# Turning the decayed keys: TensorE transposes replaced by 32 by 32 block turns on VectorE and moves within SBUF

**Trace summary.** The page is one execution under the profiler, slowest core; times in us unless marked ns, Lnnn a source line. Parts: engine busy times, 40 slices in busy tenths (PEclk is TensorE's granted clock), DMA queues, the critical chain, the costliest instruction groups (busy, mean ns, idle before and its releaser), DMA issues.

```text
span 684.3 us, 11890 instructions; the slowest of 8 cores (679.3 to 684.3 us)
## 1 busy us (share of the span) xinstructions
PE 672.4 (98%) x4716; PEld 627.6 (92%) x4716; DVE 452.8 (66%) x680; ACT 380.7 (56%) x653; POOL 111.1 (16%) x185
## 2 busy tenths in 40 slices
PE   7899989999999999999999999999999999999998
PEld 7899978888888888888999999999999999999998
DVE  3577844485888786779678787529757666665442
ACT  5879774663466555448596532477675444444331
POOL 1034422222440000004000000000312222221000
PEclk9999999999999999999999999999999999999999
DMA  8829555000027333584443225316557555555660
GB/s 222 271 85 225 125 176 163 1 1 0 16 78 207 101 108 95 152 270 157 130 154 124 93 93 186 128 58 231 172 165 229 190 178 178 181 171 169 188 203 32
DMA packets 34951, 97.62 MB, mean 143 GB/s; under 512 B 3808, under 2 KB 8928, under 8 KB 34336
## 3 DMA queue, kind: packets, MB, share of 16 engines
q1 hardware_dynamic: 34320, 94.76, 44.6%
q0 software_dynamic: 576, 2.10, 1.3%
HBM read 94.46 MB, written 3.18 MB: 143 GB/s over the span
## 4 chain that ended last, share of the span: by engine, by line
PE 90%; DVE 3%; ACT 2%; DMA 2%; issue 1%; POOL 1%; SPq 1%; DVEq 0%; ACTq 0%
PE bank L457 26%; PE bank L459 26%; PE bank L458 26%; PE bank L623 4%; DMA xt<-x_tok 2%; PE bank L608 2%; PE bank L505 2%; PE bank L723 1%; PE bank L763 1%; DVE cum L1300 1%; PE bank L746 1%; DVE wf_lo L1247 1%; SPq L1810 1%; PE bank L732 1%; DVE x_pre_lo L1268 1%
## 5 line engine op out<-in xcount | busy, mean ns | idle before, releaser
L870 ACT ACTIVATE w_hi<-w_raw 128x1024 fp32r<-128x1024 f32 (+1 forms) x108 | 112.0, 1042 | 135.2 <-PE bank L459 105.4
L1253 DVE TENSOR_TENSOR w_lo<-w_raw,w_hi 128x1024 fp32r<-128x1024 f32 (+1 forms) x108 | 129.7, 1204 | 77.9 <-ACT w_hi L870 77.5
L457 PE MATMUL bank<-h_hi,w_hi 128*128 128x264 f32 x352 | 100.2, 285 | 0.5 <-DVE h_lo L1674 0.5
L458 PE MATMUL bank<-h_lo,w_hi 128*128 128x264 f32 x352 | 99.8, 283 | 0.0
L459 PE MATMUL bank<-h_hi,w_lo 128*128 128x264 f32 x352 | 99.7, 283 | 0.0
L457 PEld LDWEIGHTS bank<-h_hi,w_hi 128*128 128x128 f32 x352 | 66.3, 188 | 0.7 <-DVE h_lo L1674 0.7
L458 PEld LDWEIGHTS bank<-h_lo,w_hi 128*128 128x128 f32 x352 | 66.3, 188 | 0.0
L459 PEld LDWEIGHTS bank<-h_hi,w_lo 128*128 128x128 f32 x352 | 66.0, 188 | 0.0
L457 PE MATMUL bank<-x_pre_hi,wf_hi 128*128 128x256 f32 x192 | 56.8, 296 | 4.3 <-DVE x_pre_lo L1268 2.3
L457 PE MATMUL bank<-x_hi,w_hi 128*128 128x264 f32 x192 | 55.1, 287 | 0.0
L458 PE MATMUL bank<-x_lo,w_hi 128*128 128x264 f32 x192 | 54.4, 283 | 0.0
(11 more groups left out here) (226 smaller groups left out, 1796.0 us busy)
## 6 DMA issues: line engine op xcount, KB each, us to landing
w_raw<-w_all SPq DMA_DIRECT2D x100, 512.0 KB, 4.0
xk_raw<-x_tok SPq DMA_DIRECT2D x63, 256.0 KB, 3.6
xt<-x_tok SPq DMA_DIRECT2D x14, 512.0 KB, 8.7
w_stage<-w_all SPq DMA_DIRECT2D x8, 512.0 KB, 9.5
x_wide_raw<-x_pre SPq DMA_DIRECT2D x8, 512.0 KB, 7.6
w_raw<-w_all SPq DMA_DIRECT2D x8, 384.0 KB, 3.9
x_raw<-x_pre SPq DMA_DIRECT2D x2, 1024.0 KB, 8.0
x_own_raw<-x_own SPq DMA_DIRECT2D x1, 1056.0 KB, 8.5
```

What stands on the lines that cost most here:

```text
L457: pe.matmul(out, sta_hi, mov_hi, start=start, stop=False, skip_group_check=loose)
L458: pe.matmul(out, sta_hi, mov_lo, start=False, stop=False, skip_group_check=loose)
L870: act_fn(w_hi[:, i % RING, 0:cols], w_raw[:, i % RING, 0:cols], ACT.Copy).then_inc(w_hi_ready, 1)
L1253: nc.vector.tensor_tensor(w_lo[:, i % RING, 0:cols], w_raw[:, i % RING, 0:cols], w_hi[:, i % RING, 0:cols].bitcast(F32), ALU.subtract).the ...
```

**Starting point.**

| | us |
|---|---|
| time, median of 3 runs (684.9 to 685.62) | 684.94 |
| time of the profiled execution | 686.05 |
| its span, slowest core | 684.3 |
| spans of the 8 cores | 679.3 to 684.3 |
| TensorE multiplies busy | 672.4 (98%) |
| VectorE busy | 452.8 (66%) |
| ScalarE busy | 380.7 (56%) |
| GpSimd busy | 111.1 (16%) |
| mean granted TensorE clock, 8 cores | 0.997 to 1.000 of full |

**Task.**

```python
q, f, i, g = split(h @ w_in)                      # h = rmsnorm(x)
fg = lb + (1 - lb) * sigmoid(f)                   # forget gate
k = 1 - fg
G = cumsum(log(fg))                               # within a chunk
new_state = exp(g_last) * state + einsum('bhsd,bhsv->bhdv', k * exp(g_last - G), v)
o = rmsnorm(o, out_gain) * silu(g)
x = x + o @ w_out
x = x + (silu(h2 @ w_gate) * (h2 @ w_up)) @ w_down   # h2 = rmsnorm(x)
```

**Modification.**

- The decayed keys are no longer turned by TensorE. VectorE turns each step's `k_dec` in 32 by 32 blocks (one instruction a step) into a new SBUF tile, `turned`.
- For each batch of four steps 16 transfers within SBUF put the blocks in place in `kraw`: each takes 32 partitions to 32 partitions, in pieces of 128 floats. They are issued in the SyncE queue, between the loads of activations and frames. There are 10 batches.
- ScalarE scales the keys by the norm factor in place in `kraw`, 512 columns at a time, instead of out of PSUM, 128 columns at a time.
- The columns of `kraw` now stand in another order within a half (by 32-column block first, then by tile), and so do the columns of the key sums. They are put in order where ScalarE and VectorE read the sums out of PSUM.
- `k_dec` has two buffers instead of four (the last step has one of its own), the last step's turn and the combination and low part of the last pair of keys move into the first units of the key sums, and GpSimd issues the copies of carried outputs at step 26 instead of step 7.

```diff
@@ -94,17 +94,21 @@
     return range(TILES * blocks_of(g)[0], TILES * (blocks_of(g)[-1] + 1))
 
 
-def turned_after(J):
-
-    return {KT * SINGLES - 1: 19, KT * SINGLES: 21, KT * SINGLES + 1: 22, KT * SINGLES + 2: 23}.get(J, J - 5 if J < KT * SINGLES else J - 3)
-
-
-def kept_after(J):
-
-    return J if J < 3 or J >= 23 else J + 2 if J < 20 else min(J + 1, 22)
-
-
-LATE_TURNS = {0: GATES - 3, 2: GATES - 2, 4: GATES - 1}
+def batch(B):
+
+    g, half = divmod(B, 2)
+    return tiles_of(g), half, KT * g + 4 * half + 3
+
+
+def turned_place(B):
+
+    return 8 * (B % 2) if B < 2 * SINGLES else 0
+
+
+SCALE_IN = {7: ((0, 0),), 8: ((0, 1),), 11: ((1, 0),), 12: ((1, 1),), 15: ((2, 0),), 16: ((2, 1),), 19: ((3, 0),), 20: ((3, 1),),
+            24: ((4, 0), (4, 1)), 27: ((5, 0), (5, 1)), 31: ((6, 0), (6, 1)), 32: ((6, 2), (6, 3)), 35: ((7, 0), (7, 1)), 36: ((7, 2), (7, 3)),
+            39: ((8, 0), (8, 1))}
+SCALE_IN_UNIT = {0: ((8, 2), (8, 3)), 5: ((9, 0), (9, 1), (9, 2), (9, 3))}
 SQUARE_IN = {4: 2, 5: 3, 8: 4, 9: 5, 16: 6, 17: 7, 18: 8, 19: 9, 24: 10, 25: 11, 26: 12, 27: 13}
 FACTORS_IN = {6: (1,), 10: (2,), 20: (3, 4), 28: (5, 6)}
 LAY_IN = {6: 1, 10: 2, 20: 3, 22: 4, 28: 5, 29: 6}
...
 COMBINE_KEYS_IN = {6: ((1, 0),), 7: ((1, 1),), 11: ((1, 2),), 12: ((1, 3), (2, 0)), 13: ((2, 1), (2, 3)), 14: ((2, 2),),
                    19: ((3, 0),), 20: ((3, 1),), 21: ((3, 2),), 26: ((3, 3),)}
-HIGH_PAIR_IN, LOW_PAIR_IN = {2: 0, 4: 1, 5: 2, 6: 3}, {4: 0, 5: 1, 6: 2, 7: 3}
+HIGH_PAIR_IN, LOW_PAIR_IN = {2: 0, 4: 1, 5: 2, 6: 3}, {4: 0, 5: 1, 6: 2}
 
...
+    k_dec, _ = place("k_dec", [P, 2, WIDE], offset=region_k_end - 2 * 4 * WIDE)
...
-    k_dec, region_raw_end = place("k_dec", [P, 4, WIDE])
+    turned, region_raw_end = place("turned", [P, 4 * 4, 4, 32])
...
+    k_dec_last = then("k_dec_last", [P, WIDE], start=region_m + 4 * (2 * KT * TB // 2 - 4 * WIDE), end=region_m + half_m)
...
 
-    def turned_here(J):
-
-        return range(max(turned_after(J - 1) + 1, 0), turned_after(J) + 1)
+    def moved_count(B):
+
+        return 16 * 16 * (B // 2 + 1)
+
+    def decayed(J):
+
+        return k_dec[:, J % 2, 0:gate_width(J)] if J < GATES - 1 else k_dec_last[:, 0:gate_width(J)]
+
+    def in_bank_order(t):
+
+        return t.rearrange("p (m i a) -> p i m a", i=4, m=4)
+
+    def bank_sums(n, d):
+
+        return bank[M_BANK[M_SET[n]][d]][:].rearrange("p (i m a) -> p i m a", i=4, m=4)
 
...
-            def turn_keys(J):
-
-                pe.wait_ge(k_dec_ready, 2 * J + 2)
-                if J >= 2:
-                    pe.wait_ge(t_kept, J - 1)
-                for i in range(len(tiles_of(J // KT))):
-                    mm = pe.transpose(bank[T_BANK[J % 2]][:, tile(i)], k_dec[:, J % 4, tile(i)], ident[:])
-                mm.then_inc(t_done, 1)
-
...
-                for turned in turned_here(J):
-                    if turned == 0:
-                        pe.wait_ge(pool_const, 2)
-                    turn_keys(turned)
...
-                if u in LATE_TURNS:
-                    turn_keys(LATE_TURNS[u])
...
-            def keep_keys_turned(J):
-
-                g, m = divmod(J, KT)
-                half, at = m // 4, m % 4 * P
-                act.wait_ge(t_done, J + 1)
-                if m == 0:
-                    act.wait_ge(factor_ready, blocks_of(g)[-1] + 1)
-                if J == GATES - KT:
-
-                    act.wait_ge(x_lo_ready, GATES)
-                for i, t in enumerate(tiles_of(g)):
-                    op = act_fn(kraw[:, 1 - half, t, at:at + P], bank[T_BANK[J % 2]][:, i * P:(i + 1) * P], ACT.Copy, scale=rstd_col[:, t:t + 1])
-                op.then_inc(t_kept, 1)
+            def scale_keys(B, i):
+
+                tiles, half, _ = batch(B)
+                if i == 0:
+                    act.wait_ge(keys_moved[B % 2], moved_count(B))
+                    act.wait_ge(factor_ready, blocks_of(B // 2)[-1] + 1)
+                to = kraw[:, 1 - half, tiles[i]]
+                op = act_fn(to, to, ACT.Copy, scale=rstd_col[:, tiles[i]:tiles[i] + 1])
+                if i == len(tiles) - 1:
+                    op.then_inc(keys_kept, 1)
 
...
-                    act_fn(to, bank[M_BANK[0][d]][:], ACT.Copy, scale=gmix[:, d:d + 1]).then_inc(m_kept, 1)
+                    act_fn(in_bank_order(to), bank_sums(n, d), ACT.Copy, scale=gmix[:, d:d + 1]).then_inc(m_kept, 1)
                 else:
-                    act_fn(to, bank[M_BANK[M_SET[n]][d]][:], ACT.Copy).then_inc(m_kept, 1)
+                    act_fn(in_bank_order(to), bank_sums(n, d), ACT.Copy).then_inc(m_kept, 1)
...
-                for upto in range(kept_after(J - 1) + 1, kept_after(J) + 1):
-                    for turned in turned_here(upto):
-                        keep_keys_turned(turned)
                 for i in x_behind_slot(J):
                     x_wide_high(g + 1 - SINGLES, i)
+                for B, i in SCALE_IN.get(J, ()):
+                    scale_keys(B, i)
...
+                for B, i in SCALE_IN_UNIT.get(u, ()):
+                    scale_keys(B, i)
...
+            def turn_keys(J):
+
+                B, first = J // 4, J % 4 == 0
+                q = turned_place(B)
+                dve.wait_ge(k_dec_ready, 2 * J + 2)
+                if first and B == 2 * SINGLES:
+                    dve.wait_ge(keys_moved[0], moved_count(B - 2))
+                    dve.wait_ge(keys_moved[1], moved_count(B - 1))
+                elif first and B > 2 * SINGLES:
+                    dve.wait_ge(keys_moved[(B - 1) % 2], moved_count(B - 1))
+                elif first and B >= 2:
+                    dve.wait_ge(keys_moved[B % 2], moved_count(B - 2))
+                blocks = decayed(J).rearrange("p (q b) -> p q b", b=32)
+                nc.vector.transpose(turned[:, q:q + gate_width(J) // 32, J % 4], blocks).then_inc(keys_turned, 1)
+
...
-                    dve.wait_ge(t_kept, KT * (SINGLES + 1))
+                    dve.wait_ge(keys_kept, 2 * (p + 1) if p < 3 else 2 * SINGLES + 2)
...
-                if J >= 1:
+                if 1 <= J < GATES - 1:
                     decay(J - 1)
+                if J >= 2:
+                    turn_keys(J - 2)
...
-                if g == GATE_GROUPS - 1 and m >= KT - AHEAD:
-                    frames_low(m - (KT - AHEAD))
+                if J == GATES - 2:
+                    frames_low(1)
+                    decay(J)
+                elif J == GATES - 3:
+                    frames_low(0)
+            turn_keys(GATES - 2)
+            dve.wait_ge(keys_turned, GATES - 1)
+            frames_low(2)
             decay(GATES - 1)
             for u in range(UNITS):
...
+                if u == 0:
+                    turn_keys(GATES - 1)
+                    combine_keys(0, 3)
+                if u == 1:
+                    keys_low(0, 3)
...
-                key = k_dec[:, J % 4, 0:w]
+                key = decayed(J)
 
                 pool.wait_ge(scan_ready, J + 1)
-                if J >= 4:
-
-                    pool.wait_ge(t_done, J - 3)
+                if J >= 2:
+                    pool.wait_ge(keys_turned, J - 1)
+                if J == GATES - 1:
...
-                if J == KT - 1:
+                if J == KT * SINGLES + 2:
...
+            def move_keys(B):
+
+                tiles, half, last = batch(B)
+                q = turned_place(B)
+                sp.wait_ge(keys_turned, last + 1)
+                if B == 2 * (GATE_GROUPS - 1):
+                    sp.wait_ge(x_lo_ready, GATES)
+                for j in range(4):
+                    for i in range(4):
+                        src = turned[32 * i:32 * i + 32, q + j:q + 4 * len(tiles):4].rearrange("p t m a -> p t (m a)")
+                        to = kraw[32 * j:32 * j + 32, 1 - half, tiles.start:tiles.stop, P * i:P * i + P]
+                        sp.dma_start(to, src).then_inc(keys_moved[B % 2], 16)
...
-            for p in range(DOUBLES):
-                for h in (1, 0):
-                    load_x_wide(p, h)
-                    for i in range(TILES):
-                        load_frames_whole(TILES * (SINGLES + 2 * p + 1 - h) + i)
+            move_keys(0)
+            load_x_wide(0, 1)
+            load_frames_whole(6)
+            load_frames_whole(7)
+            move_keys(1)
+            load_x_wide(0, 0)
+            move_keys(2)
+            load_frames_whole(8)
+            load_frames_whole(9)
+            move_keys(3)
+            load_x_wide(1, 1)
+            load_frames_whole(10)
+            load_frames_whole(11)
+            move_keys(4)
+            load_x_wide(1, 0)
+            load_frames_whole(12)
+            load_frames_whole(13)
+            move_keys(5)
 
             sp.wait_ge(wf_lo_ready, KT)
-            for u in range(UNITS):
+            for u in range(XR):
+                load_frames(u)
+            for B in (6, 7, 8):
+                move_keys(B)
+            for u in range(XR, UNITS):
+                if u == XR + 3:
+                    move_keys(9)
```

(47 more changed lines are left out.)

**Effect.** The edit cost 6.6% of the run time.

The changed kernel took 729.93 us (median of 4 runs, 729.38 to 730.64) beside 684.92 us before: a ratio of 1.0656, 95% interval 1.0638 to 1.0675. It is 45 us slower, where 8.4 us faster was forecast.

The account below looks back on a forecast made before the run. The prediction took TensorE to bound the kernel where the change acts: 684.9 - 12.3 (transposes removed) + 4 (given back in waits) = 676.6, say 676.5 us, with a range of 671 to 684.

Parts of the forecast that it names:

- TensorE bounds the stage: Where the change acts, from 40 to 80 us, TensorE was taken as the bound: busy 39.58 us of 40, VectorE 30.84.
- four transposes cost 0.44 us, 12.3 us in all: On TensorE, removing 112 transposes at 0.11 us each was to save 12.3 us, all on the path setting the end.
- VectorE's turns cost about 20 us: VectorE gets 40 block transposes, estimated at about 20 us, putting it near 37 us of 40 from 40 to 80 us.
- ScalarE is relieved: ScalarE scales keys in 28 larger operations instead of 112 small ones and should be relieved; no time given.
- Give back 4 us for the waits: Waits, mostly where the last batches meet the start of the key sums, cost 4 us; five gate-sum banks give TensorE slack.
- strongest way to the other side: Slow 512-byte-piece transfers make TensorE stand some 2 us at each of ten batches, 20 us, giving 692.6 us; slower: chance 0.13.

**Why the prediction was wrong.**

The prediction said 676.5 us (671 to 684): 12.3 us saved on TensorE, 4 us given back in waits. The kernel took 729.93 us, 45 us more than before. **The main cause is the number of transfers, 160, each of which holds the SyncE queue for about 0.64 us from one to the next**: 10 to 11 us for the 16 of a batch, in a queue whose order also feeds the loads, while ScalarE and VectorE wait in program order for the last of the 16. With the same bytes in 4 transfers a batch the kernel took 686.39 us; with those cut into 16 again 743.34 us.

Split by idle and busy time of TensorE on the slowest core of each profiled execution (idle is the span less the busy time):

| kernel | span | idle | busy |
|---|---|---|---|
| before | 684.3 | 11.9 | 672.4 |
| changed: 16 transfers a batch | 728.1 | 57.5 | 670.6 |
| 4 transfers a batch | 684.2 | 20.4 | 663.8 |
| those 4 cut into 16 again | 741.6 | 68.0 | 673.6 |
| 16 transfers a batch, scaling later | 709.1 | 41.1 | 668.0 |
| 4 transfers a batch, scaling later | 673.8 | 11.4 | 662.4 |

Point by point:

- *TensorE bounds the stage, and four transposes cost 0.44 us, 12.3 us in all.* Right, and a little too large. Once the waits were out of the way (4 transfers, scaling two or three steps later), TensorE's busy time fell by 10.0 us, with idle time as before, and the kernel took 675.02 us against 684.13, 9.1 us less. Reading the cost from the step between neighbours, and not from the duration of the transposes, gave about the right size.
- *VectorE's turns cost about 20 us, off the path, though VectorE comes near the bound with 37 us of 40 between 40 and 80 us.* Right in the cost: 24 at 419 ns and 16 at about 0.7 us are 21.2 us. VectorE came less near: in the kernel that took 675.02 us it was busy 33.01 us of these 40, and TensorE 39.42.
- *ScalarE is relieved.* Right in busy time (380.7 to 369.7 us), and without use: ScalarE stood 34.0 us waiting for the transfers.
- *Give back 4 us for the waits, since five banks give TensorE slack.* This is the step that failed. The term was 45.6 us of added idle time of TensorE, and about 10 us more of busy time: that should have fallen by 12.3 us and fell by 1.8 us. The five banks are slack against VectorE alone, and of TensorE's 57.5 us of idle time only 2.6 us ended with a bank that VectorE had freed. 25.6 us (2.1 in the kernel before) ended with the norm factors, which ScalarE lays out behind its waits for keys in its program (19.9 us of it in one stop), and 17.7 us with operands of the key sums. Part of the lost saving in busy time is the clock that fell in the gaps: over a stretch of 20 us in which TensorE worked 1.19 us the granted clock had a mean of 0.55, near the 1.2 GHz level, and its mean was 0.87 in the next 10 us of full work.
- *The prediction's strongest way to the other side: the transfers take long, 512-byte pieces between groups of 32 partitions, some 2 us of standing at each batch, 692.6 us.* The place was right, the mechanism and the size were not. The transfers landed in 2.0 us (median), and with the same bytes in the same pieces 4 a batch took 686.39 us; what was slow was issuing them. The forecast counted bytes and transfers and put no price on issuing one. The trace of the kernel before had one: two loads of 512 KB were issued in 0.91 to 1.10 us where nothing held them, about half a microsecond each, and 16 times that is 8 us a batch. Steps of the single blocks came every 2.6 us in the changed kernel before the first wait for keys, so four steps last 10.5 us: the issues of one batch fill the queue for as long as the four steps that make it, before any load is counted, and ScalarE wanted the first keys two steps after the last turn.

That the queue is held is only part of the harm. When 12 transfers of 32 bytes that nobody waits for were issued behind the 4 of each batch, so that the queue was held about as long, cores 0 to 3 took 688.4 to 695.5 us, beside 678.8 to 684.2 us on the same cores without the 12 and 719.8 to 725.8 us in the changed kernel. By difference, most of the 45 us comes from engines that wait for the last transfer of a batch in program order. And the place of that wait matters by itself: with all 16 transfers and the scaling two or three steps later the kernel took 710.85 us, and with 4 transfers the same shift made 675.02 us out of 686.39. There ScalarE had stood 10.6 us for the keys, 6.0 us of it for the first batch, which had been issued behind 2 MB of loads in the same queue.

The Trainium skill, "DMA: Bandwidth & Descriptors", section "Rules for kernel authors", says to put many small transfers together into a large one, as below 64 KB one pays mostly overhead. The runs agree in direction: transfers of 32 and 64 KB cost 43.5 us more than the same bytes in transfers of 128 and 256 KB. The same table of the Trainium skill says to issue a transfer early and to wait for its semaphore late. The runs agree: the later wait, with the scaling shifted, was worth 11.4 us with 4 transfers.

What stays open: how 4 transfers a batch could put the keys into their right partitions. The kernels with 4 left them in the wrong ones, so 675 us shows what the transposes cost, and not a time that this design has reached; with the keys in their right places the best was 710.85 us, slower than the kernel before. No run issued the transfers from another engine's queue.

**What to carry to other kernels.**

Price a transfer by its issue as well as by its bytes: count them, multiply by the time that one holds its queue in the trace (0.6 us here), and compare with the time of the steps that produce the data. Here a batch took 10 to 11 us to issue and 10.5 us to make, and the engines that wait for it in program order stood 34.0 and 27.9 us, while the packets of that queue took only 45.1% of the DMA engines' time. And when a transfer shares a queue with large loads, put the instruction that waits for it some steps later in its engine's program.

**What the runs showed that was not expected.**

- What a transfer carries hardly changed how long it held the SyncE queue: 0.67 to 0.69 us for 32 bytes in the first batches (8.07 to 8.30 us for 12), 0.64 us from one to the next for 32 or 64 KB, and mostly 0.65 to 0.67 us for 128 KB (2.60 to 2.67 us for 4).
- Putting the columns in order on the way out of PSUM cost ScalarE nothing: one copy of 128x512, written in pieces of 32 columns to other places, took 597 ns, and 598 ns in plain order before (the first line is the changed kernel, the second the one before).

```profile
L1008 ACT ACTIVATE m_sum<-bank 128x512 f32<-128x512 f32 x12 | 6.8, 597 | 0.5
...
L1008 ACT ACTIVATE m_sum<-bank 128x512 f32<-128x512 f32 x12 | 6.8, 598 | 0.5
```
